# A fused encoder layer on eight cores: x's second half loaded last, rotary angles on VectorE, the query's rotation after four gate pieces, other gate blocks among the heads

### What is the reference?

```python
def _layer(x, c, cos, sin, ...):
    mod = jax.nn.silu(c) @ w_ada + b_ada
    shift, scale, gate = jnp.split(mod, 3, axis=-1)
    h = _rmsnorm(x, norm_gain) * (1.0 + scale[:, None, :]) + shift[:, None, :]
    proj = h @ w_in
    qa, ka, va, ga, qb, kb, vb, gb = jnp.split(proj, IN_SPLITS, axis=-1)

    qa = _rope(_rmsnorm(qa.reshape(B, S, 2, 4, 64), q_norm_a), cos, sin)
    ka = _rope(_rmsnorm(ka.reshape(B, S, 2, 64), k_norm_a), cos, sin)
    ya = _windowed_gqa_sink(qa, ka, va, sink_a)            # +-128 tokens, 8 heads of 64

    qb = _rope(_rmsnorm(qb.reshape(B, S, 4, 2, 64), q_norm_b), cos, sin)
    kb = _rope(_rmsnorm(kb.reshape(B, S, 4, 2, 64), k_norm_b), cos, sin)
    yb = _diff_attention(qb, kb, vb, lam, subln_gain, lambda_init)   # softmax1 - lam * softmax2, 4 heads

    y = jnp.concatenate([ya * jax.nn.silu(ga), yb * jax.nn.silu(gb)], axis=-1) @ w_out
    return x + gate[:, None, :] * y
```

### What does the change do?

Five parts:

- The requests for the four pieces of x's second half leave the loop over k and follow the last key and value weights. ScalarE squares the first piece in the loop's last turn and the three others behind the loop; VectorE folds all of them behind the loop.
- The 16 steps that make the rotary angles, which GpSimd did before the loop, become 13 steps on VectorE, among the folds of x's first half. `scalar_tensor_tensor` does in one step what took a multiplication and an addition.
- GpSimd rotates the own B queries after four pieces of the gate's modulation, before after six.
- The eight blocks of the A gate's projection go 2, 3, 3 among the heads, before 3, 3, 2. Its weights are loaded in parts of 2 and 6 blocks, before 3 and 5.
- The eight blocks of the B gate's projection go 3, 2, 2, 1, before 3, 1, 3, 1; the second piece stands before the last head's transposes, before behind the first three windowed scores.

```diff
...
@@ -331,7 +330,6 @@
             sp.dma_start(const("identity"), consts[:, 0:P]).then_inc(load, 16)
             for q in range(4):
                 x_load(0, q)
-            second_half = {3: (0,), 5: (1,), 7: (2,)}
             for k in range(NK):
                 if k == 3:
                     sp.wait_ge(silu_mm, 1)
@@ -344,14 +342,13 @@
                 else:
                     sp.dma_start(ada_slot[0][:, D:2 * D], ada[0, :, D:2 * D]).then_inc(ada_first, 16)
                     sp.dma_start(ada_slot[0][:, 0:D], ada[0, :, 0:D]).then_inc(ada_in[0], 16)
-                for q in second_half.get(k, ()):
-                    x_load(1, q)
                 if k == 2:
                     params_load(1, gains_in)
                 if k >= 3:
                     sp.wait_ge(w_lo, 2 * (k - 2))
                 sp.dma_start(w_slot[k % 3][:, :], w_kv[k]).then_inc(w_in[k % 3], 16)
-            x_load(1, 3)
+            for q in range(4):
+                x_load(1, q)
             sp.wait_ge(shift_sum, 5)
             sp.dma_start(wkva_raw[:, :, :], w_kva).then_inc(kva_in, 16)
             sp.dma_start(const("band"), consts[:, P:]).then_inc(rest_in, 16)
@@ -377,8 +374,8 @@
             for n in range(6, NK):
                 gate_load(n)
             sp.wait_ge(proj_done, DONE["V", NT - 1])
-            sp.dma_start(w_ga[:, 0:3, :], w_own[2, :, 0:3, :]).then_inc(ga_in, 16)
-            sp.dma_start(w_ga[:, 3:NK, :], w_own[2, :, 3:NK, :]).then_inc(ga_more, 16)
+            sp.dma_start(w_ga[:, 0:2, :], w_own[2, :, 0:2, :]).then_inc(ga_in, 16)
+            sp.dma_start(w_ga[:, 2:NK, :], w_own[2, :, 2:NK, :]).then_inc(ga_more, 16)
             sp.dma_start(w_gb[:, :, :], w_own[3]).then_inc(gb_in, 16)
             sp.wait_ge(qa_done, 1)
             sp.dma_start(w_o[1][:, :, :], w_out[:, NK // 2:, :]).then_inc(wo_in[1], 16)
@@ -587,7 +584,7 @@
                 own(w_qa, qa_in, qa_done, qa_kept, first, end)
 
             def gate_a(first, end):
-                if first == 3:
+                if first == 2:
                     pe.wait_ge(ga_more, 16)
                 own(w_ga, ga_in, ga_done, ga_kept, first, end)
 
@@ -670,16 +667,16 @@
             queries_a(0, 8)
             scores(0, 0)
             scores(0, 1)
-            gate_a(0, 3)
+            gate_a(0, 2)
             scores(1, 0)
             scores(1, 1)
             turn_b(0)
-            gate_a(3, 6)
+            gate_a(2, 5)
             values_b(0)
             scores(2, 0)
             scores(2, 1)
             turn_b(1)
-            gate_a(6, 8)
+            gate_a(5, 8)
             values_b(1)
             scores(3, 0)
             scores(3, 1)
@@ -687,14 +684,14 @@
             gate_b(0, 3)
             turn(ROPE_QA)
             values_b(2)
+            gate_b(3, 5)
             turn_b(3)
             for n in range(3):
                 scores_a(n)
-            gate_b(3, 4)
             values_b(3)
             for n in range(HA + 2):
                 if n == 2:
-                    gate_b(4, 7)
+                    gate_b(5, 7)
                     sum_gate(0)
                     gate_b(7, 8)
                 if n == 4:
@@ -775,7 +772,7 @@
             split_w(0)
             high_h(0, 0, 0)
             high_h(0, 0, 1)
-            second_half = {3: 0, 5: 1, 7: 2}
+            second_half = {7: 0}
             def shift_column(k):
                 act.wait_ge(shift_sum, k + 1)
                 act.activation(shift_a[:, k:k + 1], mod_sum[:, k:k + 1], ACT.Identity, bias=param("b_shift")[:, k:k + 1]
@@ -796,14 +793,15 @@
                     if k + 1 < NK:
                         scale_column(k + 1)
                 if k == 3:
-                    act.wait_ge(angle_step, N_ANGLE_STEPS)
+                    act.wait_ge(angle_done, 1)
                     act.activation(cos_sin[:, 0, :, :].rearrange("p t d -> p (t d)"), ang_c, ACT.Sin).then_inc(setup_act, 1)
                     act.activation(cos_sin[:, 1, :, :].rearrange("p t d -> p (t d)"), ang_r, ACT.Sin).then_inc(setup_act, 1)
                 if k in second_half:
                     squares(1, second_half[k])
                 if k == 4:
                     scale_gains()
-            squares(1, 3)
+            for q in (1, 2, 3):
+                squares(1, q)
             act.wait_ge(kva_in, 16)
             act.wait_ge(shift_sum, 6)
             act.activation(wkva_hi[:, :, :], wkva_raw[:, :, :], ACT.Copy).then_inc(kva_hi_done, 1)
@@ -1008,15 +1006,34 @@
             dve.tensor_tensor(silu_diag[:, :, :], const("identity").unsqueeze(1).broadcast_to([P, NK, P]),
                               silu_c.unsqueeze(2).broadcast_to([P, NK, P]), ALU.mult).then_inc(silu_spread, 1)
             dve.tensor_scalar(param("b_scale"), param("b_scale"), 1.0, None, ALU.add).then_inc(column_step, 1)
-            dve.tensor_copy(pos_f, pos_i).then_inc(pos_set, 1)
-
+            link(dve.tensor_copy(pos_f, pos_i))
+            link(dve.tensor_tensor(ang.rearrange("p (t d) -> p t d", t=NT),
+                                   pos_f.unsqueeze(2).broadcast_to([P, NT, HD // 2]),
+                                   param("inv_freq").unsqueeze(1).broadcast_to([P, NT, HD // 2]), ALU.mult))
+            link(dve.tensor_scalar(ang_n, ang, 1.0 / (2 * np.pi), None, ALU.mult))
+            link(dve.tensor_scalar(ang_n, ang_n, MAGIC, MAGIC, ALU.add, ALU.subtract))
+            turns = two_pi_parts()
+
+            def less_turns(n):
+                link(dve.scalar_tensor_tensor(ang_r, ang_n, -turns[n], ang_r if n else ang, ALU.mult, ALU.add))
+
+            for n in range(3):
+                less_turns(n)
             for q in range(4):
+                if q == 1:
+                    less_turns(3)
+                    link(dve.tensor_scalar(ang_r, ang_r, PI_IN, -PI_IN, ALU.min, ALU.max))
+                elif q == 3:
+                    link(dve.tensor_scalar(ang_c, ang_r, np.pi / 2, None, ALU.add))
                 dve.wait_ge(x_squared, q + 1)
                 dve.tensor_tensor(x_sq[:, 2 * q, :], x_sq[:, 2 * q, :], x_sq[:, 2 * q + 1, :], ALU.add
                                   ).then_inc(x_folded, 1)
                 if q == 1:
                     dve.wait_ge(x_folded, 2)
                     dve.tensor_tensor(x_sq[:, 0, :], x_sq[:, 0, :], x_sq[:, 2, :], ALU.add).then_inc(x_summed, 1)
+            link(dve.tensor_scalar(turn_part[:, :], ang_c, PI_IN, -2 * np.pi, ALU.is_gt, ALU.mult))
+            link(dve.tensor_tensor(ang_c, ang_c, turn_part[:, :], ALU.add))
+            dve.tensor_scalar(ang_c, ang_c, PI_IN, -PI_IN, ALU.min, ALU.max).then_inc(angle_done, 1)
 
             def inverse_root(half, piece=None):
                 tokens = piece_of(piece)[1]
@@ -1123,10 +1140,9 @@
                     make_table(1, tab_kb[:, :, :, :], slice(0, NT), NT, 0)
                 elif k == 6:
                     make_table(1, tab_kb[:, :, :, :], slice(0, NT), NT, 1)
-                    add_squares(1)
             for i in range(2):
                 make_table(3, tab_ka[:, :, :, :], slice(0, WIN), WIN, i)
-            for q in (2, 3):
+            for q in (1, 2, 3):
                 add_squares(q)
             dve.wait_ge(kva_hi_done, 1)
             dve.tensor_tensor(wkva_lo[:, :, :], wkva_raw[:, :, :], wkva_hi[:, :, :].bitcast(F32), ALU.subtract
@@ -1390,51 +1406,6 @@
 
         @block.gpsimd
         def _(pool):
-            steps = [0]
-
-            def link(instruction):
-
-                steps[0] += 1
-                instruction.then_inc(angle_step, 1)
-                pool.wait_ge(angle_step, steps[0])
-
-
-            pool.wait_ge(load, 48)
-            pool.wait_ge(pos_set, 1)
-            link(pool.tensor_tensor(ang.rearrange("p (t d) -> p t d", t=NT),
-                                    pos_f.unsqueeze(2).broadcast_to([P, NT, HD // 2]),
-                                    param("inv_freq").unsqueeze(1).broadcast_to([P, NT, HD // 2]), ALU.mult))
-
-            def less_turns(parts):
-
-                for n, part in parts:
-                    link(pool.tensor_scalar(turn_part[:, :], ang_n, -part, None, ALU.mult))
-                    link(pool.tensor_tensor(ang_r, turn_part[:, :], ang if n == 0 else ang_r, ALU.add))
-
-            def quarter_further():
-
-                link(pool.tensor_scalar(ang_c, ang_r, np.pi / 2, None, ALU.add))
-                link(pool.tensor_scalar(turn_part[:, :], ang_c, PI_IN, -2 * np.pi, ALU.is_gt, ALU.mult))
-                link(pool.tensor_tensor(ang_c, ang_c, turn_part[:, :], ALU.add))
-
-            def bounded(place):
-                link(pool.tensor_scalar(place, place, PI_IN, -PI_IN, ALU.min, ALU.max))
-
-            parts = tuple(enumerate(two_pi_parts()))
-            link(pool.tensor_scalar(ang_n, ang, 1.0 / (2 * np.pi), None, ALU.mult))
-            link(pool.tensor_scalar(ang_n, ang_n, MAGIC, MAGIC, ALU.add, ALU.subtract))
-            less_turns(parts[0:3])
-
-
-            for k in range(NK):
-                if k == 0:
-                    less_turns(parts[3:])
```

(13 more changed lines are left out.)

### What did one profiled run look like?

How to read it: one execution, slowest core, us unless ns; L and a number is a source line. 1 busy time by engine, 2 the same in 40 slices (tenths; PEclk the granted TensorE clock), 3 DMA queues, 4 the chain that set the end, 5 groups by cost and what they waited for, 6 DMA issues and landing times.

```text
span 231.2 us, 2649 instructions; the slowest of 8 cores (225.9 to 231.2 us)
## 1 busy us (share of the span) xinstructions
PE 204.0 (88%) x927; PEld 151.4 (65%) x927; DVE 152.0 (66%) x253; ACT 96.1 (42%) x179; POOL 90.5 (39%) x98
## 2 busy tenths in 40 slices
PE   0673869999859999899999997799998999999994
PEld 0632748887638799788888566645575677578763
DVE  0458999999998899998663121215777965667314
ACT  2355155955383464332332111115455545966100
POOL 0797000000000432779769778630407995500000
PEclk9997788999997999999999999799999999999999
DMA  4999999999500002000084359359992215800002
GB/s 82 278 322 327 325 335 333 347 327 339 207 0 3 0 0 94 0 0 0 0 218 149 91 158 280 107 131 339 317 359 79 90 52 164 381 3 0 0 0 91
DMA packets 8510, 36.58 MB, mean 158 GB/s; under 512 B 1201, under 2 KB 1841, under 8 KB 6706
## 3 DMA queue, kind: packets, MB, share of 16 engines
q1 hardware_dynamic: 8498, 36.42, 48.8%
HBM read 35.89 MB, written 0.52 MB: 158 GB/s over the span
## 4 chain that ended last, share of the span: by engine, by line
PE 33%; DVE 24%; DMA 19%; POOL 12%; issue 4%; ACT 4%; SPq 1%; POOLq 0%; DVEq 0%; ACTq 0%
DMA ada_raw<-in_ada 7%; PE ps L658 6%; PE ps L582 6%; DMA ada_third<-in_ada 6%; DVE xt L1058 4%; DMA gate_in<-in_w_gate 4%; DMA xt<-in_x_t 3%; POOL kn L1463 3%; PE ps L611 2%; DVE h_b L1069 2%; POOL gate_row L1477 2%; DVE kn L1151 2%; POOL rot_late L1459 2%; PE ps L423 2%; DVE kn L1159 2%
## 5 line engine op out<-in xcount | busy, mean ns | idle before, releaser
L1459 POOL TENSOR_TENSOR rot<-kn,tab_kb 128x256 f32<-128x256 f32 x8 | 6.6, 851 | 58.4 <-DVE kn L1151 57.7
L1474 POOL TENSOR_TENSOR gate_in<-gate_in,small 128x512 f32<-128x512 f32 x16 | 17.3, 1080 | 19.3 <-DMA gate_in<-in_w_gate 19.3
L417 PE MATMUL ps<-wk,h_a 128*128 128x512 f32 x32 | 14.2, 444 | 8.8 <-DVE h_a L1069 4.6
L1477 POOL TENSOR_TENSOR gate_row<-gate_row,gate_in 128x512 f32<-128x512 f32 x16 | 21.3, 1330 | 1.3
L1058 DVE SCALAR_TENSOR_TENSOR xt<-xt,small,r_x 128x512 f32<-128x512 f32 (+1 forms) x17 | 13.8, 823 | 1.8 <-ACT r_x L841 1.7
L417 PEld LDWEIGHTS ps<-wk,h_a 128*128 128x128 f32 x32 | 6.5, 203 | 11.6 <-DVE h_a L1069 10.0
L417 PE MATMUL ps<-wv,h_b 128*128 128x512 f32 x32 | 14.0, 437 | 0.0
L419 PE MATMUL ps<-wk,h_a 128*128 128x512 f32 x32 | 13.9, 434 | 0.0
L1137 DVE TENSOR_REDUCE stat<-sq 128x8 f32<-128x512 f32 (+1 forms) x7 | 4.6, 663 | 14.0 <-ACT sq L821 7.1
L417 PE MATMUL ps<-wv,h_a 128*128 128x512 f32 x32 | 13.8, 430 | 0.0
L418 PE MATMUL ps<-wk,h_a 128*128 128x512 f32 x32 | 13.7, 427 | 0.0
(11 more groups left out here) (229 smaller groups left out, 569.4 us busy)
## 6 DMA issues: line engine op xcount, KB each, us to landing
xt<-in_x_t SPq DMA_DIRECT2D x8, 512.0 KB, 10.8
w_slot<-in_w_kv SPq DMA_DIRECT2D x8, 512.0 KB, 12.1
gate_in<-in_w_gate SPq DMA_DIRECT2D x16, 256.0 KB, 3.8
ada_raw<-in_ada SPq DMA_DIRECT2D x3, 1024.0 KB, 16.0
ada_more<-in_ada SPq DMA_DIRECT2D x2, 1024.0 KB, 16.0
ada_third<-in_ada SPq DMA_DIRECT2D x2, 1024.0 KB, 17.9
w_qb<-in_w_own SPq DMA_DIRECT2D x1, 2048.0 KB, 10.4
w_qa<-in_w_own SPq DMA_DIRECT2D x1, 2048.0 KB, 10.9
```

Of the source, the lines that this page charges most:

```text
L417: pe.matmul(o, h_of(slot, 0, k), w[:, k, 0, 0:n], start=(k == 0), stop=False)
L1459: pool.tensor_tensor(r[:, :, :, here], v[:, :, :, there], sin[:, :, here].unsqueeze(2).broadcast_to([P, slots, n, HD // 2]), ALU.mult).the ...
L1474: pool.tensor_tensor(gate_in[:, n % 2, :], gate_in[:, n % 2, :], silu_c[:, n // 2:n // 2 + 1].broadcast_to([P, CW]), ALU.mult).then_inc(ga ...
L1477: pool.tensor_tensor(gate_row[:, half], gate_row[:, half], gate_in[:, n % 2, :], ALU.add).then_inc(gate_sum, 1)
```

### How long did it take before?

| what | us |
|---|---|
| time, median of 3 (lowest to highest) | 243.39 (231.64 to 243.59) |
| time of the profiled execution | 233.04 |
| its span, slowest core (core 3) | 231.2 |
| spans of the eight cores | 225.9 to 231.2 |
| TensorE busy | 204.0 (88%) |
| VectorE busy | 152.0 (66%) |
| ScalarE busy | 96.1 (42%) |
| GpSimd busy | 90.5 (39%) |

### What did the forecast say?

It took VectorE, not the transfers, to pace the first stage, and TensorE to be busy on both sides of the query's wait. Gains of 0.5, 4.0 and zero made about 4.5 us off 231.6: 227.2 us, range 223.5 to 231.0.

### Faster or slower?

Change in run time: +5.4%.

The changed kernel took 244.37 us (median of four, 243.85 to 244.61), the kernel before 237.78 us (231.64 to 243.59). The ratio is 1.0537, with a 95% interval of 1.0484 to 1.0591: slower by 5.4%. It sets executions of the changed kernel in which two or four cores stood at a mean granted clock of 0.849 to 0.858 against executions of before near 232 us; in the profiled one of before (233.04 us) no core was under 0.955. The kernel before had slow executions too (243.39 and 243.59 us). In a later set of executions the same two kernels, both without such cores, stood at 1.0009 (0.995 to 1.0069).

A forecast was written before the change was run, and what follows sets the result against it.

The forecast's parts named there:

- strongest way to the other side: First stage: x's second half lands or is squared late, fold some 4 us later, first transpose adds 0.9 us: 232.5 us.
- The query's rotation, 4.0 us: Own B queries on GpSimd: rotation about 4 us earlier removes TensorE's 2.38 us wait and 1.8 us of lower clock.
- The first stage, 0.5 us gained: Up to the sums of squares: x's second half last brings modulation weights earlier; 0.5 us gained, 1.5 us either way.
- The angles in VectorE's idle time: First stage: the moved angle steps fall mostly into VectorE's idle time before the first roots; no separate size given.
- The heads, zero: Gate blocks among the heads: 0.9 us cover lost before first transpose, later waits covered; zero, at best 0.4 us gain.

### Why was the prediction wrong?

**What made the measured time.** The changed kernel was predicted 4.5 us faster, 227.2 us, and measured at 244.37 us, 5.4% slower. The cause is TensorE's granted clock on one or two pairs of neighbouring cores (cores 0 and 1, 2 and 3, 4 and 5, 6 and 7). In the traced execution two pairs went from 1.00 to 0.81 in the loop of the first stage, where core 0 did so at 37 us, and stayed there to about 196 us, apart from a stretch at 0.50 between 70 and 76 us. Their matmuls started 0.26 us apart and not 0.23 us. In all five executions the cores of such a pair had a mean clock of 0.849 to 0.858 and ended at 240.2 to 242.8 us, while the other cores ended at 224.8 to 232.7 us; the eight of the traced execution of before ended at 225.9 to 231.2 us.

That the change does this was not shown. With both kernels run on one chip, and executions without such cores compared, the changed kernel stood at 1.0009 of before (0.995 to 1.0069) on one chip and at 0.997 (0.9884 to 1.0056) on another. The kernel before had the lower clock in 34 of 70 executions and the changed one in 15 of 29. On one chip the changed kernel had it more often (6 of 12 against 8 of 35), on another less often (4 of 12 against 17 of 23). The Trainium skill (TensorE: Matmul & The Clock Gate, Seeing it yourself) describes a peak-current limiter that takes a whole die to 13/16 of the clock once three of its cores run dense matmuls. The level agrees with the traces, 0.81; the extent doesn't, for here it took pairs, and cores 4 and 5 kept 0.962 and 0.955 while 6 and 7 of their die had 0.854 and 0.858; and in 96 of 161 executions of this kernel's versions on all eight cores no core had it.

The prediction had no term for it, though it was in view: of the three times of before that stood ahead of it, two were 243.39 and 243.59 us, and it counted from the third, 231.64 us. Its strongest way to the other side ended at 232.5 us, and its range at 231.0 us.

**What brings the lower clock to one execution and not to another** stays open. That the angles' move to VectorE makes it likelier was tested, since at one point the kernels with them there had such a pair in 20 of 36 executions against 22 of 77. On a third chip the changed kernel had 4 of 12, the same kernel with the angles back on GpSimd 2 of 12, and the kernel before 17 of 23, which doesn't bear it out. Loading x's second half last doesn't look like the cause either: the three sets of executions with x last and the angles on GpSimd had such a pair in 1 of 12, 3 of 7 and 2 of 12. A smaller effect of the change on how often it comes, on the chip of the first measurement above all, was neither shown nor excluded.

**Why no gain was left where the clock held.** Of the predicted 4.5 us nothing can be measured (1.0009 and 0.997, both intervals across 1). The steps, one by one:

- *The query's rotation, 4.0 us: the mechanism is there, the size is wrong.* The term took a wait of 2.38 us, and 1.8 us of lower clock behind it, from core 3, the slowest core of the trace. In the same trace the seven others waited 0, 0, 0, 0.31, 0.36, 0.79 and 1.31 us, and all seven kept a clock of 1.00 in the 20 us where core 3 had 0.91. The time is that of whichever core comes last, so curing the worst core gains only what it stood behind the next: with the query's move and the gate blocks alone the ratio was 0.9964 (0.9917 to 1.0011), 0.8 us, which the interval doesn't part from nothing. Nor did the wait go away. GpSimd did start about 4 us sooner (0.13 us after the normalised query and not 4.27 us), but TensorE still waited 0.47 us on every core, also on those that had not waited, and the mean of the eight cores fell only from 0.64 to 0.47 us. On core 3 GpSimd was done at 142.27 us (140.98 and 1.29) and VectorE's last addition began at 143.42 us, for the split of a value block (142.81 us, 0.69 us) stands ahead of it in VectorE's order; and it took 1.76 us, where it took 0.69 us before the change. That holds on all eight cores, 1.76 or 1.77 us against 0.68 or 0.69 us. The 1.07 us more are longer than the 0.47 us that TensorE waited.
- *That addition* runs into a gate piece that now follows the rotation: GpSimd's addition, from 143.35 us to 144.64 us, ends 0.54 us before VectorE's does. The Trainium skill (SBUF — State Buffer, SBUF: two separate sides) states that VectorE with two inputs in SBUF and a GpSimd operation that reads SBUF exclude each other for a whole instruction, whichever starts first. By that rule VectorE would stand still for the 1.22 us that GpSimd's addition had left when it began; the trace agrees in the main, for VectorE's took 1.07 us longer than alone.
- *The first stage, 0.5 us gained: the sums came earlier, and what followed took it back.* From the first projection matmul to the sums of squares it was 45.23 us in the mean of eight cores before and 44.67 us with the change, 0.56 us less. But TensorE now has its loop done sooner, and waits for the three folds in a row 2.75 us where it waited 1.42 us. On core 3 the clock fell to 0.50 earlier and came back later (0.91, 0.50 and 0.73 in the three stretches of 4 us from 66 us on, against 1.00, 0.62 and 0.95 before). With x's second half put back in the loop, and all else changed, the kernel stood at 0.9929 (0.9887 to 0.9972) of before, against 1.0009 (0.995 to 1.0069) with it loaded last. So this part costs about 0.8% on that chip by the ratios, 1.9 us, and less by plain means (232.0 us against 231.4 us). In the traces of these two kernels the part gained 0.5 us up to the sums and lost 0.9 us from there to the query's transpose, so at most about 0.5 us of the cost is seen where it arises. On a second chip, with this part alone, the cores that kept their clock had a median span 1.5 us longer than before; on a third the two kernels with x loaded last had no longer ones than before (228.6 and 228.9 us against 229.0 us). A gain is not shown anywhere, and the size of the loss stays open. The prediction had named this danger for a late landing of x; it needed no late landing. That the clock behind the wait makes the loss is an inference: its mean from 62 to 82 us was 0.85 to 0.89 in the traces with x loaded last, and 0.88 to 0.95 with x in the loop, and single cores go against it.
- *The angles in VectorE's idle time, nothing lost: right.* With them back on GpSimd the ratio was 1.0000 (0.9941 to 1.0059), against 1.0009.
- *The heads, zero: near in size by the waits, wrong in place.* On core 3 the waits of 0.25 us before the first transpose, 0.75 us before the second head's values and 0.53 us before the last transpose became one of 0.93 us before the second head's scores, which the shorter first piece of the A gate uncovered, and one of 0.24 us before the first transpose. The prediction had put the 0.9 us of lost cover before that transpose. The gate blocks were not run without the query's move, so their share of the time is not known.

The sum itself is 0.1 us off: 4.5 us from 231.6 us is 227.1 us. So the forecast failed twice: by the clock of pairs of cores, for which it had no term and which no part of the change was shown to bring, and, that apart, by a 4.0 us term that only one core of the trace carried in full, beside a move of x that gained nothing.

### What carries over to other kernels?

Before pricing a wait from the slowest core's trace, read the same wait on all the cores: what one core pays in full and seven in part or not at all is worth the distance to the next core, not the whole wait. Where the times of a kernel fall into two groups, as 231.64 us and 243.39 and 243.59 us did here, find out what parts them before predicting from one of them. Where a comparison comes out far from what the rows allow, look at each core's granted clock first; a ratio between executions at different clocks says nothing of the change. Loading the less urgent half last shortens the loop, but if its fold then stands behind the loop in one piece, TensorE's wait there grows, here from 1.42 to 2.75 us, and the gain can be gone again. Before moving GpSimd work, look at what its next operation will run beside: here a gate piece came to stand beside VectorE's addition and made it 1.07 us longer.

### What did the runs show of the hardware?

- A third level of TensorE's clock, 0.81, besides 0.50 and 1.00. It came to neighbouring cores together: of 161 executions whose clocks are on record 65 had it, on 85 pairs, and never on one core of a pair alone. In the one traced closely it began without a wait ahead of it at 37 us and ended near 196 us; in a second trace of such cores (the kernel before with the angles on VectorE) it began before 38 us and ended between 190 and 194 us. TensorE was busy without a break where it ended.
- One such pair costs about 11 us of 232 us (medians of 242.6 us with and 231.6 us without, the changed kernel on one chip), and nine of the 19 executions with more than one pair took 251.6 to 256.5 us, each of them with both pairs of one die.
- An addition of two SBUF tiles on VectorE took 1.76 us beside a GpSimd addition and 0.69 us alone, on all eight cores, and the GpSimd multiplication behind it 1.49 us where others took 1.04 us.
